# Modulation groups in threes with one turn for three, and gate groups inside the norms behind the mixers

## The edit

The 12 x 5 groups are listed one by one for the step that makes them; the gate groups of steps 2 and 5 move to the mixer steps 1 and 4, where they are loaded during the output product and multiplied in the norm. Three groups in a row use one PSUM bank: the condition's nine columns stand at columns 0, 9 or 18 of the 32 stationary ones, so each group adds to rows of its own. One copy and one turn follow for the three; a turn has two matmuls for each run of neighbouring places. The pieces inside the second product are now 32, 18 and 32 (steps 0, 2, 3) where they were 40, 16 and 40.

```diff
-ADAS = {0: (1, 2), 1: (), 2: (3,), 3: (4, 5), 4: (), 5: ()}
+TRIO = 3
+SCALES, GATES = range(GATE_GROUP), range(GATE_GROUP, GROUPS)
+ADAS = {0: [(m, g) for m in (1, 2) for g in SCALES] + [(1, g) for g in GATES],
+        1: [(2, g) for g in GATES],
+        2: [(3, g) for g in range(GROUPS)],
+        3: [(m, g) for m in (4, 5) for g in SCALES] + [(4, g) for g in GATES],
+        4: [(5, g) for g in GATES],
+        5: []}
+IN_PRODUCT = {0: 32, 1: 0, 2: 18, 3: 32, 4: 0, 5: 0}
...
 def pieces_at(n):
 
-    places = {0: (), 1: ((5, END), (5,)) * KT, 2: ((4, 8, END), (4, 8)) * KT}[len(ADAS[n])]
-    slots = [(s, t) for s, ts in enumerate(places) for t in ts]
+    slots = [(s, t) for s in range(2 * KT) for t in ((5,) if n == 2 and s % 2 else (5, END))]
     at = {}
-    for q in range(2 * (GROUPS * len(ADAS[n]) - AFTER) if slots else 0):
+    for q in range(IN_PRODUCT[n]):
         at.setdefault(slots[min(q + 1, len(slots) - 1)], []).append(q)
...
+        ada_even = put("ada_even", [128, NADA, KT // 2, ADA_W], F32, R_HID + 4 * KT * NTOK)
...
+        def c_window(t, v):
+
+            return c_act[:, t, 9 * (TRIO - 1 - v):9 * (TRIO - 1 - v) + 32]
...
-                def body(i):
-                    for k in range(2):
-                        chunk(chunks_before(n, True) + i * 2 + k, k, mixer_out[n][:, :, bass.ds((i * 2 + k) * 128, 128)], KT)
-                with sp.Fori(0, KT // 2 - 1) as i:
-                    body(i)
-                early_chunk(n)
-                body(KT // 2 - 1)
+                q, total = 0, 2 * len(ADAS[n])
+                for s in range(KT):
+                    if s == KT - 2:
+                        early_chunk(n)
+                    chunk(chunks_before(n, True) + s, s % 2, mixer_out[n][:, :, s * 128:(s + 1) * 128], KT)
+                    while q < min(total, 2 * (s - 1)):
+                        piece(n, q)
+                        q += 1
...
+            def turn_trio(n, i):
+
+                pe.wait_ge(rows_copied, GROUPS + trios_before(n) + i + 1)
+                places = [turned_at(m, g) for m, g in trios(n)[i]]
+                first = [v for v, (bank, at) in enumerate(places) if v == 0 or places[v - 1] != (bank, at - 18)]
+                for v0, v1 in zip(first, first[1:] + [len(places)]):
+                    bank, at = places[v0]
+                    turned = ps[:, bank, at:at + 18 * (v1 - v0)].rearrange("p (v c) -> p v c", c=18)
+                    for u in range(2):
+                        mm = pe.matmul(turned[:, :, u * 9:u * 9 + 9], ada_sums[:, i % 2, u * 128:(u + 1) * 128],
+                                       four_parts[:, 9 * v0:9 * v1].rearrange("p (v c) -> p v c", c=9), start=True, stop=True)
                 mm.then_inc(ada_turned, 1)
 
-            def piece(n, q, bank):
+            def piece(n, q):
...
+                i, v = q // (2 * TRIO), q // 2 % TRIO
+                ends = q + 1 == min(2 * TRIO * (i + 1), 2 * len(ADAS[n]))
                 for t in range(KT // 2):
-                    at = q % 2 * (KT // 2) + t
-                    mm = pe.matmul(ps[32 * t:32 * t + 32, bank, 0:ADA_W], c_act[:, at, :], ada_w[:, q % NADA, t, :],
-                                   start=at < KT // 2, stop=at >= KT // 2)
+                    mm = pe.matmul(ps[32 * t:32 * t + 32, trio_bank(n, i), 0:ADA_W], c_window(q % 2 * (KT // 2) + t, v),
+                                   ring(n)[:, q % NADA, t, :], start=q % (2 * TRIO) == 0, stop=ends)
                 mm.then_inc(ada_used, 1)
...
             def norm_sums(n):
...
-                for i in after:
-                    group(n, i)
-                    if i > after[0]:
-                        turn_group(n, i - 1)
-                if after:
-                    turn_group(n, after[-1])
+                for q in range(IN_PRODUCT[n], 2 * len(ADAS[n])):
+                    piece(n, q)
+                for i in gap_trios(n):
+                    turn_trio(n, i)
...
-                if ADAS[n]:
-                    group_sums(n, after_groups(n)[0])
                 act.wait_ge(delta_steps, 3 * n + 3)
                 act.wait_ge(eps_ready, 2)
                 act.activation(dev, dev, ACT.Sqrt, bias=eps_ln[:, :]).then_inc(dev_done, 1)
-                for i in after_groups(n)[1:]:
-                    group_sums(n, i)
+                for i in gap_trios(n):
+                    trio_sums(n, i)
...
                 if n + 1 < last:
                     modulate(n + 1)
-                    if ADAS[n]:
-                        gate(n + 1)
-                        for m in ADAS[n][1:]:
-                            modulation(m)
-                            gate(m)
+                    gate(n + 1)
+                    if n in (0, 3):
+                        modulation(n + 2)
```

More of the change, by code:

```diff
@@ L51 @@
 GATE_GROUP = 2 * D // ADA_W
-AFTER = GROUPS - GATE_GROUP
 FIRST_LAG = 3
-ADAS = {0: (1, 2), 1: (), 2: (3,), 3: (4, 5), 4: (), 5: ()}
+TRIO = 3
[7 more added lines that the diff above has]
+IN_PRODUCT = {0: 32, 1: 0, 2: 18, 3: 32, 4: 0, 5: 0}
 END = FH
@@ L72, in groups_before, with trios, trios_before, gap_trios @@
 def groups_before(n):
[L74 to L80, removed]
-def turned_before(m, part):
-    n = max(i for i in range(m) if m in ADAS[i])
-    return groups_before(n) + ada_order(n).index((m, (GATE_GROUP if part == 0 else GROUPS) - 1)) + 1
+    return sum(len(ADAS[i]) for i in range(n))
+def trios(n):
+    return [ADAS[n][i:i + TRIO] for i in range(0, len(ADAS[n]), TRIO)]
+def trios_before(n):
+    return sum(len(trios(i)) for i in range(n))
+def turned_before(m, part):
+    group = (m, (GATE_GROUP if part == 0 else GROUPS) - 1)
+    n = [i for i in range(m) if group in ADAS[i]][0]
+    return trios_before(n) + ADAS[n].index(group) // TRIO + 1
+def gap_trios(n):
+    return range(IN_PRODUCT[n] // (2 * TRIO), len(trios(n)))
 def pieces_at(n):
-    places = {0: (), 1: ((5, END), (5,)) * KT, 2: ((4, 8, END), (4, 8)) * KT}[len(ADAS[n])]
-    slots = [(s, t) for s, ts in enumerate(places) for t in ts]
+    slots = [(s, t) for s in range(2 * KT) for t in ((5,) if n == 2 and s % 2 else (5, END))]
     at = {}
-    for q in range(2 * (GROUPS * len(ADAS[n]) - AFTER) if slots else 0):
+    for q in range(IN_PRODUCT[n]):
         at.setdefault(slots[min(q + 1, len(slots) - 1)], []).append(q)
@@ L132, in host_tables @@
     unit[:, np.arange(8), np.arange(8)] = 1
-    four_parts = np.zeros((128, 9), f)
-    for r in range(9):
+    four_parts = np.zeros((128, 9 * TRIO), f)
+    for r in range(9 * TRIO):
         four_parts[r::32, r] = 1
@@ L226, in build_step @@
         dev = sq[:, 0]
-        res = new("res", [128, 1710])
+        res = new("res", [128, 1701 + 9 * TRIO])
         ident, ones, mean_w = res[:, 0:128], res[:, 128:256], res[:, 256:384]
@@ L235, in build_step @@
         head_mean = res[:, 1509:1637]
-        four_parts = res[:, 1701:1710]
+        four_parts = res[:, 1701:1701 + 9 * TRIO]
         unit = res[:, 1637:1701].rearrange("p (b c) -> p b c", b=8)
@@ L239, in build_step @@
         params = new("params", [128, 4 * 128])
-        c_t = new("c_t", [128, KT, 9])
-        c_act = new("c_act", [128, KT, 32])
+        c_t = put("c_t", [128, KT, 9], F32, R_H + 24576)
+        c_act = new("c_act", [128, KT, 32 + 9 * (TRIO - 1)])
         mod = new("mod", [128, 3, MT, 9])
         root_try = new("root_try", [128, 1])
-        mod_b = new("mod_b", [128, KT, 9])
+        R_SM = region(4 * 256)
+        mod_b = put("mod_b", [128, KT, 9], F32, R_SM)
         samp8 = new("samp8", [128, 8])
@@ L308, in build_step @@
         ret_state = new("ret_state", [128, 4, HD])
-        sm = {t: new("sm_" + t, [128, 64]) for t in ("new", "max", "den", "col")}
+        sm = {t: put("sm_" + t, [128, 64], F32, R_SM + 256 * u) for u, t in enumerate(("new", "max", "den", "col"))}
         eps_gn = new("eps_gn", [128, 1])
@@ L420, in turned_at, with trio_bank, ring @@
             return (6, 144 + (g - GATE_GROUP) * 18) if second else (7, ADA_W + (g - GATE_GROUP) * 18)
-        def group_bank(n, i):
-            return {-3: 3, -2: 2, -1: 3}.get(i - GROUPS * len(ADAS[n]), 7)
+        def trio_bank(n, i):
+            return {0: 3, 1: 2}[i - gap_trios(n)[0] - IN_PRODUCT[n] % (2 * TRIO) // 2] if 2 * TRIO * i >= IN_PRODUCT[n] else 7
+        def ring(n):
+            return ada_even if n == EVEN else ada_w
+        def c_window(t, v):
+            return c_act[:, t, 9 * (TRIO - 1 - v):9 * (TRIO - 1 - v) + 32]
         def mixed_tile(t):
@@ L532, in piece @@
                 if q < NADA:
-                    sp.wait_ge(chunk_used, chunks_before(n, True))
+                    sp.wait_ge(chunk_used, chunks_before(n, True) + (1 if n == EVEN else 0))
                 else:
                     sp.wait_ge(ada_used, GROUPS + 2 * groups_before(n) + q - NADA + 1)
-                half, (m, g) = q % 2 * (KT // 2), ada_order(n)[q // 2]
-                sp.dma_start(ada_w[:, q % NADA, :, :], ada_view(m)[:, half:half + KT // 2, g * ADA_W:(g + 1) * ADA_W]
```

(45 more changed lines are left out.)

## The program it belongs to

```python
mods = (jax.nn.silu(c) @ w_ada[l] + b_ada[l]).reshape(B, 1, N_MOD, D_MODEL)
sh, sc, g = mods[:, :, 0], mods[:, :, 1], mods[:, :, 2]
f = _swiglu(x * (1.0 + sc) + sh, w_ffn_in[l, 0], w_ffn_out[l, 0])
x = _layernorm(DEEPNORM_ALPHA * x + 0.5 * g * f, ln_g[l, 0], ln_b[l, 0])
sh, sc, g = mods[:, :, 3], mods[:, :, 4], mods[:, :, 5]
h = x * (1.0 + sc) + sh
...
x = _layernorm(DEEPNORM_ALPHA * x + g * y, ln_g[l, 1], ln_b[l, 1])
sh, sc, g = mods[:, :, 6], mods[:, :, 7], mods[:, :, 8]
f = _swiglu(x * (1.0 + sc) + sh, w_ffn_in[l, 1], w_ffn_out[l, 1])
x = _layernorm(DEEPNORM_ALPHA * x + 0.5 * g * f, ln_g[l, 2], ln_b[l, 2])
```

## Baseline

| | before |
|---|---|
| time, median of 3 runs | 2399.42 us (2395.73 to 2406.4) |
| profiled execution, its own time | 2399.58 us |
| its span | 2397.8 us |
| mean granted clock of TensorE | 0.968 of full |
| TensorE matmuls busy | 2275.1 us, 95% |
| VectorE, ScalarE, GpSimd busy | 35%, 30%, 38% |
| PE on the chain that ended last | 80% |
| read from memory, 305 to 385 us (second product, step 0) | 230 GB/s |
| read from memory, 840 to 892 us (output product, step 1) | 74 GB/s |

### One profiled run, no edit

One profiled execution on the slowest core, in us unless ns is written; L12 is line 12 of the kernel. 1 busy time (PEld: TensorE's weight loads), 2 busy tenths in 40 slices (PEclk: granted clock), 3 DMA queues, 4 the chain that ended last, 5 costly groups with the idle time before them and its releaser, 6 DMA issues.

```text
span 2397.8 us, 44766 instructions
## 1 busy us (share of the span) xinstructions
PE 2275.1 (95%) x18650; PEld 2127.4 (89%) x18650; DVE 846.7 (35%) x1001; ACT 726.8 (30%) x1049; POOL 904.9 (38%) x473
## 2 busy tenths in 40 slices
PE   7999999989998798999999999999999989999996
PEld 5999988869984388999999899998889979999995
DVE  1222213226768554222124422212343463222133
ACT  4222222252234325222222522222242225222223
POOL 2344432334420235444434444432344444444442
PEclk8999999989999998999999999999999989999998
DMA  9232376626746421323553232366623322233331
GB/s 309 81 95 87 97 236 190 207 87 195 217 130 197 143 86 55 95 87 95 188 174 98 62 96 88 89 203 195 208 89 96 89 72 71 87 94 90 103 88 48
DMA packets 455586, 300.60 MB, mean 125 GB/s; under 512 B 20446, under 2 KB 435006, under 8 KB 455350
## 3 DMA queue, kind: packets, MB, share of 16 engines
q1 hardware_dynamic: 455478, 299.04, 41.0%
HBM read 293.45 MB, written 5.55 MB: 125 GB/s over the span
## 4 chain that ended last, share of the span: by engine, by line
PE 80%; issue 7%; DVE 4%; POOL 4%; SPq 2%; ACT 1%; DMA 1%; POOLq 0%; DVEq 0%; ACTq 0%
PE ps L822 71%; PE ps L845 2%; POOL x L490 2%; POOL w_lo L759 2%; PE ps L884 1%; DVE sq L1833 1%; PE ps L835 1%; SPq L556 1%; SPq L551 1%; POOL samp_t L503 1%; DMA ada_w<-w_ada 1%; PE ps L898 1%; DVE x L1813 1%; DMA ada_first<-w_ada 0%; DVE h_lo L1799 0%
## 5 line engine op out<-in xcount | busy, mean ns | idle before, releaser
L759 POOL TENSOR_TENSOR w_lo<-raw,w_hi 128x1024 fp32r<-128x1024 f32 (+1 forms) x303 | 791.7, 2613 | 1230.5 <-ACT w_hi L1441 1230.3
L822 PE MATMUL ps<-h_hi,w_hi 128*128 128x260 f32 x3584 | 726.7, 284 | 15.1 <-DVE h_lo L2102 8.9
L822 PE MATMUL ps<-h_hi,w_lo 128*128 128x260 f32 x3584 | 724.5, 284 | 0.0
L822 PE MATMUL ps<-h_lo,w_hi 128*128 128x260 f32 x3584 | 723.7, 284 | 0.0
L1441 ACT ACTIVATE w_hi<-raw 128x1024 fp32r<-128x1024 f32 (+1 forms) x303 | 341.3, 1127 | 1159.4 <-PE ps L822 1089.6
L822 PEld LDWEIGHTS ps<-h_hi,w_hi 128*128 128x128 f32 x3584 | 555.3, 189 | 22.1 <-DVE h_lo L2102 9.3
L822 PEld LDWEIGHTS ps<-h_hi,w_lo 128*128 128x128 f32 x3584 | 555.1, 189 | 0.0
L822 PEld LDWEIGHTS ps<-h_lo,w_hi 128*128 128x128 f32 x3584 | 553.7, 189 | 0.0
L822 PE MATMUL ps<-hid_hi,w_hi 128*128 128x260 f32 x1408 | 294.5, 290 | 0.0
L2169 DVE TENSOR_TENSOR gated<-silu_a,ps 128x520 f32<-128x520 f32 x88 | 61.3, 697 | 656.8 <-PE ps L822 638.2
L822 PE MATMUL ps<-hid_hi,w_lo 128*128 128x260 f32 x1408 | 283.9, 283 | 0.0
(11 more groups left out here) (294 smaller groups left out, 1719.1 us busy)
## 6 DMA issues: line engine op xcount, KB each, us to landing
raw<-w_ffn_in SPq DMA_DIRECT2D x173, 512.0 KB, 3.6
ada_w<-w_ada SPq DMA_DIRECT2D x120, 512.0 KB, 6.3
raw<-w_ffn_out SPq DMA_DIRECT2D x64, 704.0 KB, 4.5
pages<-cache_k SPq DMA_DIRECT2D x64, 256.0 KB, 3.3
pages<-cache_v SPq DMA_DIRECT2D x64, 256.0 KB, 3.4
raw<-w_in_even SPq DMA_DIRECT2D x27, 512.0 KB, 5.3
raw<-w_in_odd SPq DMA_DIRECT2D x23, 512.0 KB, 3.6
ada_first<-w_ada SPq DMA_DIRECT2D x10, 1024.0 KB, 11.9
```

Of the source, the lines that this page charges most:

```text
L759: pool.tensor_tensor(w_lo[:, k, 0:kt, :], raw[:, k, 0:kt, :], w_hi[:, k, 0:kt, :].bitcast(F32), ALU.subtract).then_inc(chunk_cut, chunks)
L822: mm = pe.matmul(ps[:, 2 * q + half, 0:HT], w[:, k, t, :], v[:, kt0 + t, half, :], start=start and t == 0 and step == 0, stop=stop and t = ...
```

## On the chip

| | before | after |
|---|---|---|
| time, median | 2400.27 us (2395.73 to 2406.4, 4 runs) | 2368.34 us (2363.45 to 2370.39, 4 runs) |
| span of the profiled execution | 2397.8 us | 2366.9 us |
| its own time | 2399.58 us | 2368.72 us |
| second product, step 0 | 168.30 us | 153.93 us |
| second product, step 2 | 142.77 us | 143.01 us |

(A second product is counted from its first matmul to the first summing matmul of the norm behind it.) The three products account for 30.8 of the 30.9 us between the two spans.

A forecast was written before the change was run, and what follows sets the result against it. TensorE, busy 95% of the span, was taken as the bound. Steps 0 and 3 -22.8 us, step 2 -0.3, crossing turns +1.5 to 2: about -21 us, with 0 to 3 us allowed per mixer's loads; likeliest 2380 us, range 2371 to 2390.

The forecast's parts named there:

- The price of the removed work: Second products of steps 0 and 3: 0.77 us per piece, 0.35 us per turn, 11.4 us less each, 22.8 us together.
- the wide second products run without a gap: Second products: TensorE never waits there, so work taken out shortens the run nearly one for one.
- Turns that cross from one modulation to the next: Threefold turns needing four matmuls instead of two where a trio crosses modulations: some five, adding 1.5 to 2 us.
- The moved groups: Gaps behind steps 1 and 4: eight pieces take some 4 us, fit into 10.16 us of TensorE idle time, free.
- The loads beside the output products: Each mixer's output product: 4 MB more read may delay a weight chunk, 0 to 3 us allowed for each.
- Step 2's product: Second product of step 2: two pieces more and five turns fewer, 1.5 - 1.8 = -0.3 us.

## Afterwards

### Why the prediction was wrong in size, and what it had right

The prediction forecast 2380 us and no less than 2371 us; the kernel took 2368.3 us. A piece is a few small float32 matmuls of the modulation, a turn the two matmuls that bring a finished group to the partitions; both stand between the matmuls of a step's second product.

The main cause of the 32 us: work and stalls left the second products of steps 0 and 3, where TensorE sets the pace. They took 168.30 and 170.59 us before and 153.93 and 153.94 us after; with the product of step 2 (142.77 and 143.01 us) that is 30.8 of the 30.9 us by which the profiled span shrank. About 22 us of it are removed pieces and turns, and 9.0 us, counted from start to start, are four waits of TensorE and a slow clock that the change took away with them (8.4 us by the idle columns and the clock). That closes the sum: 22.8 us for the two products at the prediction's prices, 0.2 us for step 2, less 1.3 us for three turns of double length, and 9.0 us make 30.7 us.

- **The price of the removed work was right.** The prediction took 0.77 us for a piece of modulation inside a product and 0.35 us for a turn, eight pieces and fifteen turns fewer in each of the two products: 22.8 us. The trace after shows the same prices, 0.77 and 0.36 us, and a turn for three groups of one modulation is no longer than one for a single group. With the gate groups moved and each group still turned by itself the kernel took 2376.0 us, with one turn for three groups and the gate groups left in the products 2387.6 us, both against 2400.8 us.
- **The step that failed was "the wide second products run without a gap".** Those of steps 0 and 3 did not; the prediction put their waits at nothing. In each of the two TensorE waited for the first piece's load (1.10 and 1.87 us) and for a copy by ScalarE ahead of one turn (1.94 and 1.93 us); behind the 1.87 us wait the granted clock was 0.57 over four microseconds, 1.5 us more. These waits stood in the profile of the kernel before, as idle columns of 3.0 and 3.9 us beside the groups of the very pieces and turns that the change re-places, and the prediction did not use them. The kernel before with all its pieces and turns, but with two pieces in each product three tiles later, took 2390.0 us, and its two products were 3.95 and 6.30 us shorter, of which 0.7 us in each is a saving of pieces that came to stand in pairs. So the waits count in full without any work being removed, and they hang on where a piece or a turn stands: with the first piece left at its place and one turn for three groups, the load waits stayed (1.64 and 1.79 us) and the copy waits went.
- **Turns that cross from one modulation to the next were slightly overcharged.** The prediction added 1.5 to 2 us for five turns of four matmuls. Three of them stand in second products, one each in steps 0, 2 and 3, at about 0.44 us more, so 1.3 us; the other two lie in norms, where TensorE is idle.
- **The moved groups cost next to nothing in the gaps behind the mixers, as forecast.** TensorE idled 10.16 us there before and 5.50 us with the eight pieces, and the norm's length behind step 1 stayed (16.63 and 16.65 us from its sums to the next matmul). With those groups, their loads and their turns left out of the changed kernel it took 2370.05 us against 2368.3 us with them (medians, whose runs overlap). At like granted clock a norm with the groups is 0.1 to 0.3 us longer than one without.
- **The loads beside the output products cost nothing that shows.** The prediction allowed up to 3 us for each mixer. Step 1's output product took 51.35 us after and 51.25 us before, at 153 and 73 GB/s, and step 4's mixer took 196.7 us after and 197.0 us before, from its first projection to the sums of its norm.
- **Step 2's product** was forecast 0.3 us shorter and came out 0.24 us longer: two pieces more (1.54 us), five turns fewer (1.75 us), and the 0.44 us of its one crossing turn, which the prediction had put into another term.

Two steps are argued from the traces and not isolated. That the copy came late because VectorE's subtraction (3.71 us, median 0.70 us) had to wait for GpSimd's cut (3.37 us, started 0.2 us earlier) is read from their times alone: no run took the cut away. It is not a single case: 23 of the 48 subtractions in the trace before take 2.9 to 3.7 us, and each ends 0.55 to 0.57 us behind a cut that started ahead of it. By the Trainium skill, page "SBUF — State Buffer", section "SBUF: two separate sides", a VectorE operation with two SBUF inputs and a GpSimd operation that reads SBUF exclude each other: the one that starts first has the port for its whole instruction. The rows agree, as 3.71 us is the rest of the cut, 3.16 us, and little more than half a microsecond. And the clock: behind the waits of 1.10, 1.64, 1.79, 1.93 and 1.94 us in these products it did not fall, behind the one of 1.87 us it did; what decides it stays open, and so does whether the 1.5 us were lost in every execution of the kernel before.

### What to carry to other kernels

Before counting what a change removes from a stage that looks saturated, read the idle column of the very instructions that it moves: a stage that is 98% busy (165.3 of 168.3 us here) can hold several microseconds of stalls that belong to places, not to work, and a new schedule can remove or move them. When small work is interleaved with a long product, place the first piece after its load has landed, keep a copy that another engine makes clear of that engine's own late waits, and put pieces in pairs: the change from and to the product is paid once. Work that must be done and has no hurry is nearly free in a gap that another engine's chain sets (0.1 to 0.3 us here), and the time for that is best taken from the idle time ahead of the first instruction behind the gap.

### What the runs showed of the hardware

- A turn (two matmuls) with 27 moving columns takes what one with 9 takes: 0.36 and 0.35 us for four instructions. At this size the columns do not set its time.
- A change between the product's matmuls and small float32 ones costs about 0.1 us on each side; two pieces together take 1.20 us with their changes, two apart 1.54 us.
- A single 1.87 us wait of TensorE was followed by four microseconds at a granted clock of 0.57. The traces of the kernel before and of the one with one turn for three groups but no moved groups show six waits of 1.1 to 1.9 us for loads and copies inside these products; behind the other five the clock stayed at 1.00.
- The norm behind a mixer took 15.1 to 15.2 us where the granted clock was 1.00 over its first six microseconds (four of the twelve such norms in six traces) and 16.4 to 16.7 us where it was 0.72 (eight of twelve).
- A burst of loads ran at 347 to 364 GB/s beside a TensorE at full clock (the kernel after, 1575 to 1584 us), and the output product of step 1 kept its length when its traffic rose from 73 to 153 GB/s.
